# Three rounded passes for the chunk and state products of seven mLSTM heads

### Which function is being tuned?

```python
s = jnp.einsum('bhtd,bhsd->bhts', qc, kc) * jnp.exp(dmat - m_row[..., None])
num = (jnp.einsum('bhts,bhsv->bhtv', s, vc)                      # chunk product
       + w_inter[..., None] * jnp.einsum('bhtd,bhdv->bhtv', qc, C))   # carry product
den = jnp.sum(s, axis=-1) + w_inter * jnp.einsum('bhtd,bhd->bht', qc, n)
hc = num / jnp.maximum(jnp.abs(den), jnp.exp(-m_row))[..., None]
...
C_new = decay[..., None, None] * C + jnp.einsum('bhs,bhsd,bhsv->bhdv', wk, kc, vc)   # state product
n_new = decay[..., None] * n + jnp.einsum('bhs,bhsd->bhd', wk, kc)
...
y = jax.nn.sigmoid(o) * hsum * jax.nn.silu(z)
```

### What does the change do?

For heads 0 to 6, the chunk and state products take three passes of 258 columns over rounded high and low parts (the value tile gets a zero column beside the ones); the carry product stays float32, and head 7 stays as it was. ScalarE makes the high parts of values, key rows and weighted scores; VectorE the low parts of values and scores; GpSimd the low parts of the key rows, all low parts over the raw tile's place. Values, queries, keys and gate have one buffer each instead of two; values load in two parts, after steps 6 and 8 of the head before. VectorE does the query product between the scores' low parts and the y of the head before, and the next head's exponents are spread otherwise over the steps.

```diff
+        V_PARTS = (((0, 1), (3, 7)), ((1, 3), (7, 9)))
+        def rounded(h):
+            return h < H - 1
...
+            def load_values(j, part):
+                for t0, t1 in V_PARTS[part]:
+                    sp.dma_start(V[:, t0:t1, 0:DV], v_dram[j, t0 * P:t1 * P].rearrange("(t p) c -> p t c", p=P)
+                                 ).then_inc(v_in[part][0], 16)
...
                         context_state(h)
+                if qkv and ml:
+                    if post:
+                        sp.wait_ge(y_out, h * 16)
+                    load_gate(h)
+                    for part, s in enumerate((6, 8)):
+                        multiplied(sp, h, s)
+                        load_values(j, part)
...
         def on_gpsimd(pool):
             pool.wait_ge(new_m_out, 32)
+            for h in range(H - 1):
+                for d in range(2):
+                    pool.wait_ge(kw_hi, 2 * h + d + 1)
+                    pool.tensor_tensor(KWLO[:, d, :], KW[:, d, :], KWHI[:, d, :].bitcast(F32), ALU.subtract).then_inc(kw_lo, 1)
...
                     pe.wait_ge(p_ready, h + 1)
-                    k_rows_out(pe, h)
-                    pe.wait_ge(*since(v_in, 16 * (h + 1)))
+                    if rounded(h):
+                        pe.wait_ge(kw_lo, 2 * h + 2)
+                    else:
+                        k_rows_out(pe, h)
                     if post:
                         pe.wait_ge(post_out, h * 5)
+                if s < 2:
+                    if rounded(h):
+                        pe.wait_ge(v_lo, 4 * h + 2 * s + 2)
+                    else:
+                        pe.wait_ge(*since(v_in[s], 32 * (h + 1)))
...
+                def products(bank, left, left_hi, left_lo, t, stop):
+                    if not rounded(h):
+                        return pe.matmul(bank[:, 0:DV1], left, V[:, t, 0:DV1], start=True, stop=stop)
+                    for m, (x, v) in enumerate(((left_hi, VHI), (left_hi, VLO), (left_lo, VHI))):
+                        ins = pe.matmul(bank[:, 0:DVP], x, v[:, t, :], start=m == 0, stop=stop and m == 2)
+                    return ins
...
-                        pe.matmul(KV[d][:, 0:DV1], KW[:, d, t * P:(t + 1) * P], V[q][:, t, :], start=True, stop=True
-                                  ).then_inc(kv_done, 1)
+                        products(KV[d], KW[:, d, cols], KWHI[:, d, cols], KWLO[:, d, cols], t, True).then_inc(kv_done, 1)
...
-                    ins = pe.matmul(NUM[d][:, 0:DV1], DM[q][:, d, cols], V[q][:, t, :], start=True, stop=s == 0)
+                    ins = products(NUM[d], DM[q][:, d, cols], DMHI[:, d, cols], DMLO[q][:, d, cols], t, s == 0)
...
+            def values_hi(h, part):
+                act.wait_ge(*since(v_in[part], 32 * (h + 1)))
+                for t0, t1 in V_PARTS[part]:
+                    act.activation(VHI[:, t0:t1, 0:DV], V[:, t0:t1, 0:DV], ACT.Copy).then_inc(v_hi, 1)
+
+            def k_rows_hi(h):
+                k_rows_out(act, h)
+                for d in range(2):
+                    act.activation(KWHI[:, d, :], KW[:, d, :], ACT.Copy).then_inc(kw_hi, 1)
+
+            def scores_hi(h, q):
+                if h:
+                    multiplied(act, h - 1, 8)
+                for r, (t0, t1) in enumerate(ROUNDS):
+                    act.wait_ge(ks_out, h * 3 + r + 1)
+                    w = slice(t0 * P, t1 * P)
+                    act.activation(DMHI[:, :, w], DM[q][:, :, w], ACT.Copy).then_inc(p_hi, 1)
...
                 if ml:
+                    if rounded(h):
+                        values_hi(h, 0)
                     w_split_hi(act, *pair(j, jobs(j)[0] + 1))
...
                     weigh_k(h)
+                    if rounded(h):
+                        k_rows_hi(h)
+                        scores_hi(h, 1 - p)
+                        values_hi(h, 1)
...
                     ins.then_inc(ks_out, 1)
+                dve.wait_ge(ks_out, h * 3 + 3)
+                if rounded(h):
+                    for r, (t0, t1) in enumerate(ROUNDS):
+                        dve.wait_ge(p_hi, h * 3 + r + 1)
+                        w = slice(t0 * P, t1 * P)
+                        ins = dve.tensor_tensor(DMLO[q][:, :, w], DM[q][:, :, w], DMHI[:, :, w].bitcast(F32), ALU.subtract)
+                    ch.link(ins)
                 dve.wait_ge(carry_in, h * 32 + 32)
-                ch.link(dve.tensor_tensor(QW[:], QW[:], QT[q][:].unsqueeze(1).to_broadcast([P, 2, T]), ALU.mult))
-                dve.wait_ge(ks_out, h * 3 + 3)
+                ch.link(dve.tensor_tensor(QW[:], QW[:], QT[:].unsqueeze(1).to_broadcast([P, 2, T]), ALU.mult))
                 dve.sem_inc(p_ready, 1)
...
+            def values_lo(h, part):
+                for n, (t0, t1) in enumerate(V_PARTS[part]):
+                    dve.wait_ge(v_hi, 4 * h + 2 * part + n + 1)
+                    dve.tensor_tensor(VLO[:, t0:t1, 0:DV], V[:, t0:t1, 0:DV], VHI[:, t0:t1, 0:DV].bitcast(F32), ALU.subtract
+                                      ).then_inc(v_lo, 1)
...
                 elif qkv:
+                    values_lo(h, 0)
                     split(1)
                     head_scalars(h)
                     weigh_scores(h, q)
                     if post:
-                        finish_y(h - 1, p)
+                        finish_y(h - 1)
+                    values_lo(h, 1)
                     steps(0)
                     split(2)
-                    for s in range(1, 8):
-                        steps(s)
-                        if s < 5:
-                            exponents(j, p, (s - 1,))
-                    steps(8)
+                    steps(1)
+                    exponents(j, p, (0,))
+                    steps(2)
+                    exponents(j, p, (1,))
+                    steps(3, 4)
+                    exponents(j, p, (2,))
+                    steps(5)
+                    exponents(j, p, (3,))
+                    steps(6, 7, 8)
```

More of the change, by code:

```diff
@@ L2500, in o_z_gates @@
                 "early_sum": early_sum}
-    DV1 = DV + 1
+    DV1, DVP = DV + 1, DV + 2
     SEQ0 = 37
@@ L2508, in mlstm @@
         z = [h_at]
-        by_parity = [(sb(f"q_t_{p}", [P, T], at=z), sb(f"k_t_{p}", [P, T], at=z)) for p in range(1)]
-        V0 = sb("v_rows_0", [P, NT, DV1], at=z)
-        DM0 = sb("decay_matrix_0", [P, 2, T], at=z)
+        VHI = sb("v_rows_hi", [P, NT, DVP], F32R, at=z)
+        KWHI = sb("k_rows_hi", [P, 2, T], F32R, at=z)
+        DMHI = sb("decay_matrix_hi", [P, 2, T], F32R, at=z)
+        assert z[0] >= h_at + EARLY * 8 * D + 4 * 2 * 2 * 4 * P
+        QT, KT = sb("q_t", [P, T], at=z), sb("k_t", [P, T], at=z)
+        VLO = sb("v_rows_lo", [P, NT, DVP], F32R, at=list(z))
+        V = sb("v_rows", [P, NT, DVP], at=z)
         last_at = list(z)
@@ L2514, in mlstm @@
         TZ = sb("z_tanh", [P, T], at=last_at)
-        G = [sb(f"out_gate_{p}", [P, 2 * T], at=z) for p in range(2)]
-        V1 = sb("v_rows_1", [P, NT, DV1], at=z)
-        by_parity.append((sb("q_t_1", [P, T], at=z), sb("k_t_1", [P, T], at=z)))
+        DMLO = [sb("decay_matrix_lo_0", [P, 2, T], F32R, at=list(z))]
+        DM0 = sb("decay_matrix_0", [P, 2, T], at=z)
+        G = sb("out_gate", [P, 2 * T], at=z)
         TOK = sb("token_scalars", [P, 3, 2, H, NT], at=z)
@@ L2529, in mlstm @@
         z = [rest]
+        DMLO.append(sb("decay_matrix_lo_1", [P, 2, T], F32R, at=list(z)))
         DM1 = sb("decay_matrix_1", [P, 2, T], at=z)
         QW = sb("q_carry", [P, 2, T], at=z)
+        KWLO = sb("k_rows_lo", [P, 2, T], F32R, at=list(z))
         KW = sb("k_rows", [P, 2, T], at=z)
         HS = sb("h_rows", [P, NT, DV], at=z)
-        QT, KT = ([t[n] for t in by_parity] for n in range(2))
-        V = [V0, V1]
         DM = [DM0, DM1]
+        V_PARTS = (((0, 1), (3, 7)), ((1, 3), (7, 9)))
+        kw_hi, kw_lo, p_hi, v_hi, v_lo = (sem(s) for s in (
+            "k_rows_hi_ready", "k_rows_lo_ready", "scores_hi_ready", "v_rows_hi_ready", "v_rows_lo_ready"))
+        def rounded(h):
+            return h < H - 1
         BANK = [PS[:, 1, 0], PS[:, 1, 1], PS[:, 1, 2], PX[:, 0], PX[:, 1]]
@@ L2555, in mlstm @@
         chain = sem("mlstm_dve_chain")
-        k_weighted, v_in = (mod_turned, 6), (mod_rows, 2 + GU + V_UNITS)
+        k_weighted, v_in = (mod_turned, 6), [(mod_rows, 2 + GU + V_UNITS), (sem("v_rows_1278_loaded"), 0)]
         def first_tile(j):
@@ L2630, in context_state, with store_y, load_gate @@
                                      CC[:, d, DV:DV1]).then_inc(cc_out, 16)
-            def store_y(h, p):
+            def store_y(h):
                 sp.wait_ge(post_out, h * 5 + 5)
                 sp.dma_start(y_dram[ds(h * 2, 2)].rearrange("b p t -> p b t"),
-                             G[p][:].rearrange("p (b t) -> p b t", b=2)).then_inc(y_out, 16)
-            def load_gate(h, p):
-                sp.dma_start(G[p][:].rearrange("p (b t) -> p b t", b=2),
+                             G[:].rearrange("p (b t) -> p b t", b=2)).then_inc(y_out, 16)
+            def load_values(j, part):
```

(80 more changed lines are left out.)

### What does the profiler show before the change?

How to read it: one execution, slowest core, us unless ns; L and a number is a source line. 1 busy time by engine, 2 the same in 40 slices (tenths; PEclk the granted TensorE clock), 3 DMA queues, 4 the chain that set the end, 5 groups by cost and what they waited for, 6 DMA issues and landing times.

```text
span 1970.8 us, 28968 instructions
## 1 busy us (share of the span) xinstructions
PE 1940.2 (98%) x11964; PEld 1817.0 (92%) x11964; DVE 1189.1 (60%) x1855; ACT 736.2 (37%) x1084; POOL 112.1 (6%) x121
## 2 busy tenths in 40 slices
PE   6999999999999999999999999999999999999998
PEld 4999999999998888899999999999999999998887
DVE  5688888544654376777666544426767666454344
ACT  6677775222234355343333322322111222324322
POOL 0032312000020000010010000000000000000000
PEclk9999999999999999999999999999999999999999
DMA  8212211633235554132222233271444444525554
GB/s 313 70 50 67 64 52 49 240 132 121 90 99 173 178 166 150 58 103 68 68 79 76 68 113 96 77 232 56 140 143 153 153 153 153 113 82 185 179 171 144
DMA packets 247014, 240.01 MB, mean 122 GB/s; under 512 B 16296, under 2 KB 211936, under 8 KB 246768
## 3 DMA queue, kind: packets, MB, share of 16 engines
q1 hardware_dynamic: 242000, 225.63, 36.6%
q0 software_dynamic: 4736, 12.65, 1.8%
q10 hardware_dynamic: 160, 0.05, 0.0%
HBM read 189.63 MB, written 48.66 MB: 121 GB/s over the span
## 4 chain that ended last, share of the span: by engine, by line
PE 93%; ACT 2%; DVE 2%; DMA 1%; issue 1%; SPq 1%; DVEq 0%; ACTq 0%
PE psum_groups L132 33%; PE psum_groups L1288 20%; PE psum_groups L1968 8%; PE psum_extra L1968 6%; PE psum_groups L1978 5%; PE psum_extra L1978 3%; PE psum_groups L2772 3%; PE psum_extra L2765 3%; PE psum_groups L2774 3%; PE psum_groups L746 1%; PE psum_groups L1066 1%; PE psum_groups L1989 1%; PE psum_groups L150 1%; PE psum_groups L2732 1%; PE psum_groups L1055 1%; PE psum_extra L1080 1%
## 5 line engine op out<-in xcount | busy, mean ns | idle before, releaser
L1288 PE MATMUL psum_groups<-w_out,y_tile_hi 128*128 128x512 f32 x1008 | 317.5, 394 | 0.0
L132 PE MATMUL psum_groups<-h_hi,w_hi 128*128 128x384 f32 x1296 | 312.1, 348 | 1.0 <-ACT v_rest L2199 0.7
L132 PE MATMUL psum_groups<-h_lo,w_hi 128*128 128x384 f32 x1296 | 296.4, 336 | 0.0
L132 PE MATMUL psum_groups<-h_hi,w_lo 128*128 128x384 f32 x1296 | 296.3, 336 | 0.0
L132 PEld LDWEIGHTS psum_groups<-h_hi,w_hi 128*128 128x128 f32 x1296 | 230.6, 189 | 7.6 <-issue 3.3
L132 PEld LDWEIGHTS psum_groups<-h_lo,w_hi 128*128 128x128 f32 x1296 | 232.7, 188 | 0.0
L132 PEld LDWEIGHTS psum_groups<-h_hi,w_lo 128*128 128x128 f32 x1296 | 232.2, 188 | 0.0
L1288 PEld LDWEIGHTS psum_groups<-w_out,y_tile_hi 128*128 128x128 f32 x1008 | 189.6, 188 | 42.4
L1288 PE MATMUL psum_groups<-w_out,y_tile_lo 128*128 128x512 f32 x504 | 198.1, 393 | 0.0
L1288 PEld LDWEIGHTS psum_groups<-w_out,y_tile_lo 128*128 128x128 f32 x504 | 94.8, 188 | 20.9
L309 DVE TENSOR_TENSOR y_tile_lo<-y_tile_raw,y_tile_hi 128x512 fp32r<-128x512 f32 x126 | 80.0, 685 | 33.9 <-ACT y_tile_hi L305 33.5
(11 more groups left out here) (496 smaller groups left out, 3909.3 us busy)
## 6 DMA issues: line engine op xcount, KB each, us to landing
y_tile_raw<-y_scratch SPq DMA_DIRECT2D x126, 256.0 KB, 2.9
w_raw<-in_w_in_o SPq DMA_DIRECT2D x44, 512.0 KB, 10.1
w_raw<-in_w_in_e SPq DMA_DIRECT2D x32, 512.0 KB, 4.0
w_mod_rest<-in_w_mod SPq DMA_DIRECT2D x4, 4096.0 KB, 15.6
y_scratch<-mixed_y POOLq DMA_DIRECT2D x16, 576.0 KB, 3.2
v_rows<-value_scratch SPq DMA_DIRECT2D x8, 1152.0 KB, 13.4
y_scratch<-out_gate SPq DMA_DIRECT2D x8, 1152.0 KB, 14.3
w_out_raw<-in_w_out_e SPq DMA_DIRECT2D x16, 512.0 KB, 5.2
```

Source lines behind the costliest of these rows:

```text
L132: ins = pe.matmul(PS[:, group, j, 0:JW], w[:, slot, k * P:(k + 1) * P], h(k0 + k)[:, j * JW:(j + 1) * JW], start=start and k == 0 and m == ...
L1288: ins = pe.matmul(bank(n), y, w[part], start=k == 0 and m == 0, stop=k == 2 * KC - 1 and m == 2)
```

### How long did it take before?

| | |
|---|---|
| profiled execution | 1972.35 us, span 1970.8 us |
| granted TensorE clock | 0.998, 1.00 in every window of the heads |
| busy share of the span | PE 98%, DVE 60%, ACT 37%, POOL 6% |
| one head, 1450 to 1505 us (55 us) | PE 55.00, DVE 38.10, ACT 11.15, POOL 0 us busy |
| PE's waits for others from 1330 to 1790 us | 0.7 us in one wait |
| rounding copy of weights (ACT, 128x1024) | 1058 ns |
| low part of weights (DVE, 128x1024) | 1498 ns |
| low part of output weights (POOL, 128x1024) | 2524 ns |

### What happened to the run time?

The edit cost 1.0% of the run time.

The changed kernel takes 1993.22 us, median of four runs (1992.78 to 1994.23), against 1973.45 us for the kernel before beside it: a ratio of 1.0101, 95% interval 1.0088 to 1.0113. It is slower by 20 us where about 8 us less were forecast, and the time is outside the range of 1956 to 1973 us.

The account below looks back on a forecast made before the run. TensorE was taken to bound the heads: 17.8 us less from rounded passes, against about 9 us of waits before step 0 and perhaps 1 us more on VectorE, net gain about 8 us. Forecast 1964.5 us, between 1956 and 1973.

Parts of the forecast that it names:

- TensorE bounds the heads: Stage of the eight heads: TensorE busy throughout, its waits 0.7 us in all, so removed time and new waits count fully.
- 238 products lose 0.075 us each as three rounded passes, 17.8 us: State and chunk products of seven heads: 0.435 us each in full precision, 0.36 as three passes; 17.8 us less TensorE time.
- GpSimd's part has room before step 0: Before a head's step 0: GpSimd's share of the new work fits in the time available; no cost was given.
- its 5.5 us: VectorE, per head: added low parts of scores and values, from the weight split's 1058 and 1498 ns for 1024 columns.
- The rest of the chain into step 0: Before step 0: scores rounded near 1541, last low part 1542.6, y products done about 1548.3, some 1.5 us late.
- ScalarE's copies: ScalarE, per head: rounding copies add five to six microseconds.
- no loss was counted: Waits before step 0: only the six heads with a predecessor lose time, about 9 us together.
- The prediction's bad case: Values' buffer late, or low parts holding step 0 4 us a head and steps: 28 us waits, about 1983 us; slower 0.15.

Follow-up runs that it names:

- the 13 runs: The kernel before, unchanged, measured beside the four follow-up kernels: 1972.45 us.

### Why was the prediction wrong?

**The main cause.** The change is slower because GpSimd's subtraction for the key rows blocks VectorE's subtractions for the low parts of the scores, which run at the same time and are on the way to step 0, the first products of a head. In each of the seven heads two equal VectorE subtractions took about 1.76 and 3.68 us beside GpSimd; with GpSimd idle and the same instructions on the other engines they took 1.22 us each. That held up the last y product of the head before (VectorE's last work ahead of step 0), TensorE waited 3.7 us before step 0 where it had not waited at all, and after that idle time it ran at the lower clock for a while. With GpSimd's work left out the kernel took 1961.76 us against 1993.22: 31.5 us, of which 21.2 are waits (26.3 us against 5.1) and the rest, 10.3, agrees with what the clock cost.

**TensorE bounds the heads: right.** The prediction counted any TensorE time and any new wait in full. TensorE was busy throughout before, and every wait that the change made is in the time.

**238 products lose 0.075 us each as three rounded passes, 17.8 us: right, slightly large.** A step fell from 4.18 to 3.89 us, 0.29 us for its four products. With GpSimd idle the kernel is 10.7 us below the kernel before and still waits 5.1 us; with the scores' low parts left out it is 8.1 us below and still waits 8.1 us. Both give about 16 us for the passes.

**"GpSimd's part has room before step 0": the step that failed.** The prediction asked only when GpSimd would be done with the low parts of the key rows, and put what they do to others at nothing. GpSimd was done at 1501.50 us, 3.6 us before TensorE reached step 0, so the room was there. What was not asked is which VectorE instructions run beside it. VectorE's low parts were put at about 5.5 us a head for scores and values together, so some 2.75 for the scores; the scores' measured 2.7 us with GpSimd idle and 5.7 beside it.

The sign of this stood in the trace of the kernel before. The prediction names 1498 ns for the low part of 1024 columns of weights as the source of its 5.5 us. That is a mean over 56 subtractions, and it does not give 5.5: the 4608 columns of scores and values would make 6.7 us by it. Shortest, median and longest, and one of the long ones with the GpSimd instruction in which it began:

```profile
L115 DVE TENSOR_TENSOR w_lo<-w_raw,w_hi x56: 1212/1225/3430, 31.8 to 1725.1; 128x1024 fp32r<-128x1024 f32 x56
106.53 3.51 POOL L684 TENSOR_TENSOR tanh_then_state<-tanh_then_state 128x1024 f32<-128x1024 f32 x1
107.70 3.42 DVE L115 TENSOR_TENSOR w_lo<-w_raw,w_hi 128x1024 fp32r<-128x1024 f32 x1
```

Seven of the 56 began inside such a GpSimd instruction, in an earlier stage, and took 3.42 or 3.43 us; the other 49 took 1.21 to 1.23 us.

The rest of the chain into step 0 was sized well: ScalarE was done 11.0 us behind the head's first key turn where near 12 were expected, the query product took 2.56 us and the y products 2.8. ScalarE's copies in all took 7.0 us a head where five to six were counted, but the last 1.1 us of them, for values, come behind the scores' copies and hold up none of this chain. With GpSimd idle the wait was 0.7 us a head where 1.5 was expected, and 1961.76 us lies within the range given. The first head, which has no y to make and for which no loss was counted, waited too: 4.2 us, and 1.1 with GpSimd idle.

In the trace the block lasts to the end of the other engine's instruction, and it goes both ways. Both of VectorE's subtractions ended 1.1 us after the GpSimd subtraction in which they began, which is about their own length alone. GpSimd's second subtraction in turn took 3.66 us beside VectorE's first; where VectorE had no subtraction to run, two of GpSimd's took 5.31 us together, and here 6.31. VectorE's weighing of the scores takes one input from PSUM. Its last two instructions ran inside GpSimd's first subtraction (1495.19 to 1497.90) and were not blocked, with 0.28 and 0.29 us as in the kernel before; the last of them:

```profile
1495.64 0.29 DVE L2990 TENSOR_TENSOR decay_matrix<-decay_matrix,psum_groups 128x128 f32<-128x128 f32 x1
```

The query product, whose inputs are both in SBUF, grew from 2.56 to 4.45 us when VectorE made no low parts of the scores and so the query product was the one to meet GpSimd.

The Trainium skill has this as a rule ("SBUF — State Buffer", section "Who interferes with whom"): a VectorE instruction with two SBUF inputs contends with a GpSimd instruction that reads SBUF. Its section "SBUF: two separate sides" adds that whichever starts first keeps the shared pair of ports for the whole instruction. The trace agrees, with the 3.68 us against 1.22.

With GpSimd's 5.3 us placed on the path wherever VectorE had SBUF subtractions to do, the sum would have had a term of about 3 us a head (5.7 against 2.7). The prediction's bad case, low parts that hold step 0 by 4 us a head and the steps as well, 28 us of waits and 1983 us, came near the measured 26.3 us of waits. It named no reason for low parts that long, none of the waits were in the steps or on values, and it left out the clock, so the nearness is in part luck.

**The clock was not in the sum at all.** A wait was priced at its own length. TensorE stood idle for 3.67 us, and the passes then started 0.215 us apart instead of 0.12, at 1.2 GHz; the stretch from step 0 to step 1 took 4.52 us. With 3.5 us of useless products in place of the idle time, and VectorE's chain as late as ever, that stretch took 3.10 us and the kernel 1982.49 us: 10.7 us, 1.5 us a head, for the clock. Idle times of 0.7 us with GpSimd idle, and of 1.1 us without the scores' low parts, left the granted clock at 1.00. The Trainium skill's page "TensorE: Matmul & The Clock Gate" names the same two levels, the lower after idleness (section "What's actually happening"); the trace agrees, with the mean of 0.65 behind the wait.

**The sum again.** About 16 us less from the passes, 26.3 us of waits and 10.7 us of clock more: 21 us slower. Measured were 19.8 us against the kernel before beside it, and 20.8 against the 1972.45 us of the 13 runs from which the 16 us are reckoned.

**Single buffers, later value loads, moved exponents: feared in part, and free.** The prediction's bad case had the values land late. With all of these kept and the products back in full precision the kernel took 1972.16 us, 0.9996 of the kernel before (0.9986 to 1.0006).

### What carries over to other kernels?

Before work is given to an idle GpSimd, list the VectorE instructions that will run beside it: where they read two operands from SBUF, one engine stood still here while the other worked, and if VectorE's are on the way to the bounding engine, GpSimd's time is on that way as well. Where TensorE is the bound, look at every new idle time for its second price, the clock behind it: here 3.7 us of waiting cost 5.2. A price taken as a mean should be looked at with its shortest and longest: 1498 ns hid 1.22 and 3.42 us. A helper's deadline being met says nothing of what it holds up meanwhile.

### What did the hardware show that was not expected?

One VectorE subtraction of 128x1024 took 1.22 us with GpSimd idle, and 1.76 or 3.68 us by where it began relative to GpSimd's. Leaving out the subtraction that was blocked moved the block to the next instruction of its kind, and a 2.56 us product became 4.45 us.
